# Twenty weight slots in two rings, and a reordered front part, in an encoder layer with 32 experts

### What is the reference?

```python
# x: 256 tokens x 1024, mem: 256 x 1024; 32 experts, the best 4 for each token
h = rms_norm(x)
z = h @ w_in                                   # 1024 x 6144
y_a = (rg_lru_bidirectional(conv4(x_rnn)) * gelu(g_rnn)) @ w_rnn_out
y_b = silu(layer_norm(conv31(c_val * sigmoid(c_gate)))) @ w_conf_out
x = x + (gate_a * y_a + gate_b * y_b) @ w_out
k, v = split(rms_norm(mem) @ w_kv)
x = x + softmax((rms_norm(x) @ w_q) @ k.T / 16) @ v @ w_o        # 4 heads
t = rms_norm(x)
top, idx = top_k(t @ router_w + router_b, 4)
for e in range(32):                            # for the tokens that chose e
    g, u = split(t[tok] @ w_up[e] + b_up[e])   # 1024 x 2048
    g, u = minimum(g, 7), clip(u, -7, 7)
    y[tok] += weight * ((u + 1) * g * sigmoid(1.702 * g) @ w_down[e] + b_down[e])
return rms_norm(x + y)
```

### What does the change do?

The expert weights get twenty slots in two rings: sixteen hold chunks of w_up, four those of w_down. Up chunks of a job are loaded when the up chunks two jobs earlier have been used, down chunks when those one job earlier have been used, and the order of the loads is up chunks of job u, then down chunks of job u - 1; the down chunks of the last job are loaded by themselves at the end. Ahead of the loop twenty chunks are loaded. To make room, working tiles of the jobs and of the output are moved.

In the part ahead of the experts the products of v are split as the others are (three products of parts). The first of them is moved ahead of the "ya" products, and one each behind the "wo" products and "sum_x1", so that one of them instead of two is left behind the scores. The last two gate products ("gb", 2 and 3) go ahead of the gates of the second LRU direction. On ScalarE and VectorE the splits, the roots, the squares of x and the small steps for lambda are reordered to match.

```diff
-SLOTS = 16
+UP_SLOTS = 16
+DOWN_SLOTS = DOWN_CHUNKS
+SLOTS = UP_SLOTS + DOWN_SLOTS
 MAIN_SLOTS = 12
-GROUP = SLOTS // 4
+GROUP = 4
+USED_BASE = 32
...
-    + [("ln_mean", 0), ("ga", 3), ("gb", 0), ("ln_var", 0), ("gb", 1)]
-    + [(n, i) for i in range(4) for n in ("ra1", "ri1")] + [("gb", 2), ("gb", 3)]
-    + [("yb", i) for i in range(4)] + [("ya", i) for i in range(4)]
-    + [("wo", i) for i in range(4)] + [("v", 0), ("sum_x1", 0), ("v", 1)]
+    + [("ln_mean", 0), ("ga", 3), ("gb", 0), ("ln_var", 0), ("gb", 1), ("gb", 2), ("gb", 3)]
+    + [(n, i) for i in range(4) for n in ("ra1", "ri1")]
+    + [("yb", i) for i in range(4)] + [("v", 0)] + [("ya", i) for i in range(4)]
+    + [("wo", i) for i in range(4)] + [("v", 1), ("sum_x1", 0), ("v", 2)]
     + [("q", i) for i in range(4)]
-    + [("score", h) for h in range(HEADS)] + [("v", 2), ("v", 3)]
+    + [("score", h) for h in range(HEADS)] + [("v", 3)]
...
-SPLIT = [x for x in CHUNKS if x[0] != "v"]
-SPLIT_AT = {name: i for i, name in enumerate(SPLIT)}
...
+        v_hi = split_tile("v_hi", [P, KT, T], place["ring"] + 8 * CHUNK * 4)
+        v_lo = split_tile("v_lo", [P, KT, T], place["ring"] + 9 * CHUNK * 4)
...
+        gc, uc, act = sig[:, 0], sig[:, 1], sig[:, 1]
...
-        more_slots = [x[:, :, :].rearrange("p k t -> p (k t)")[:, 0:CHUNK] for x in (glu, xr, gl, hT)]
-        expert_slot = ([ring[:, 10, :], ring[:, 11, :], more_slots[2], ring[:, 7, :], ring[:, 8, :], more_slots[1],
-                        more_slots[0], ring[:, 9, :]] + [ring[:, i, :] for i in (3, 4, 0, 5, 1, 6, 2)]
-                       + [more_slots[3]])
-        y_sb = xT[:, :, :].rearrange("p (t k) c -> p t (k c)", t=TT)
-        gfin = cv[:, 0:4, :].rearrange("p k t -> p (k t)")
+        flat = lambda x: x[:, :, :].rearrange("p k t -> p (k t)")[:, 0:CHUNK]
+        places = ([ring[:, 10, :], ring[:, 11, :], flat(gl), ring[:, 7, :], flat(xr), flat(glu), ring[:, 8, :],
+                   ring[:, 9, :], flat(cv), flat(lru_h)] + [ring[:, i, :] for i in (3, 4, 1, 5, 2, 6, 0)]
+                  + [flat(hT), flat(xT), val[:, :, :].rearrange("p m d -> p (m d)")])
+        expert_slot = places[0:UP_CHUNKS] + places[JOB_CHUNKS:SLOTS] + places[UP_CHUNKS:JOB_CHUNKS]
+        y_sb = hT[:, :, :].rearrange("p (t k) c -> p t (k c)", t=TT)
+        gfin = lru_u[:, 4:8, :].rearrange("p k t -> p (k t)")
...
+            def slot_of(u, c):
+                return (UP_CHUNKS * u + c) % UP_SLOTS if c < UP_CHUNKS else UP_SLOTS + c - UP_CHUNKS
+            def load_first(n):
+                e, c = divmod(n, JOB_CHUNKS)
+                load_expert(slice(e, e + 1), c, slot_of(e, c))
...
+            sp.wait_ge(bup_ready, 1)
+            load_first(8)
             wait_product(sp, "v", 3)
+            load_first(6)
             load_first(7)
-            for i, slots in enumerate(((8,), (9, 10), (11, 12), (13, 14, 15))):
-                wait_product(sp, "o", i)
-                for slot in slots:
-                    load_first(slot)
             sp.wait_ge(job_out_ready, 1)
             for half in range(2):
                 sp.dma_start(job_out[CAP * half:CAP * half + NE, :],
                              b_down[:, 512 * half:512 * (half + 1)]).then_inc(bdown_in, 16)
-            def load_chunk(expert, u, c, first_chunk):
-                n = u * JOB_CHUNKS + c
-                sp.wait_ge(chunk_used, first_chunk + n + 1)
-                load_expert(expert, c, n % SLOTS)
-            for n in range(SLOTS, GROUP * JOB_CHUNKS):
-                u, c = divmod(n, JOB_CHUNKS)
-                load_chunk(slice(u, u + 1), u, c, 0)
+            wait_product(sp, "attn", 3)
+            load_first(9)
+            for i, places_free in enumerate(((10,), (11, 12), (13, 14), (15, 16, 17))):
+                wait_product(sp, "o", i)
+                for n in places_free:
+                    load_first(n)
+            wait_product(sp, "logitT")
+            load_first(18)
+            wait_product(sp, "htok", 3)
+            load_first(19)
+            def load_job(up_expert, down_expert, u, first_chunk):
+                for c in range(JOB_CHUNKS):
+                    sp.wait_ge(chunk_used, first_chunk + (USED_BASE + JOB_CHUNKS * (u - 2) + c + 1))
+                    load_expert(up_expert if c < UP_CHUNKS else down_expert, c, slot_of(u, c))
+            for u in (2, 3):
+                load_job(slice(u, u + 1), slice(u - 1, u), u, 0)
...
+                    last_e = sp.snap((e0 + (NE - 1)) & (NE - 1))
+                    last_reg = sp.to_reg(last_e)
                     for u in range(GROUP):
-                        e = sp.snap(e0 + u)
-                        for c in range(JOB_CHUNKS):
-                            load_chunk(bass.ds(e, 1), u, c, first_chunk)
+                        up_e = sp.snap(e0 + u)
+                        down_e = sp.snap(e0 + (u - 1)) if u else last_e
+                        load_job(bass.ds(up_e, 1), bass.ds(down_e, 1), u, first_chunk)
+            all_chunks = sp.snap(rounds * (NE * JOB_CHUNKS))
+            for c in range(UP_CHUNKS, JOB_CHUNKS):
+                sp.wait_ge(chunk_used, all_chunks + (USED_BASE - 2 * JOB_CHUNKS + c + 1))
+                load_expert(slice(NE - 1, NE), c, slot_of(0, c))
...
-            a.wait_ge(lam_abs, 1)
-            a.activation(lam[:, 2], lam_ps[:, 0], ACT.Exp).then_inc(lam_exp, 1)
             for half in range(2):
                 ks = slice(HALF * half, HALF * (half + 1))
                 a.wait_ge(x_in[half], 16)
                 a.activation(lru_a[:, ks, :], xT[:, ks, :], ACT.Square).then_inc(x_sq, 1)
+            a.wait_ge(lam_abs, 1)
+            a.activation(lam[:, 2], lam_ps[:, 0], ACT.Exp).then_inc(lam_exp, 1)
...
+            merge_gate("ga", 3)
             a.wait_ge(centred, 1)
             a.activation(ln_squares, cv[:], ACT.Square).then_inc(ln_sq, 1)
             a.wait_ge(lam_ready, 1)
             lru_tanhs(0)
             lru_exponentials(0)
             lru_powers(0)
+            root(3, stat("ln_var"))
             lru_roots(0)
-            root(3, stat("ln_var"))
-            merge_gate("ga", 3)
-            split_after("ga", 3)
             merge_gate("gb", 0)
-            split_after("gb", 0)
             merge_gate("gb", 1)
             a.wait_ge(ln_ready, 1)
             for m in range(KT):
                 a.activation(cv[:, m, :], cv[:, m, :], ACT.Silu, bias=par[:, m, P_LN_B:P_LN_B + 1],
                              scale=par[:, m, P_LN_G:P_LN_G + 1]).then_inc(swish_ready, 1)
+            merge_gate("gb", 2)
+            merge_gate("gb", 3)
             lru_sigmoids(1, range(4))
             lru_tanhs(1)
             lru_exponentials(1)
             lru_powers(1)
             lru_roots(1)
-            merge_gate("gb", 2)
-            merge_gate("gb", 3)
             split_after("yb", 0)
+            split_after("yb", 1)
             for i in range(4):
                 a.wait_ge(lru_ready, i + 1)
                 a.activation(lru_hi[:, 2 * i:2 * i + 2, :], scan_in[i], ACT.Copy).then_inc(lr_hi, 1)
-            split_after("yb", 1)
             split_after("yb", 2)
             split_after("yb", 3)
-            a.dma_start(gfin, g_final.to_broadcast([P, D])).then_inc(gfin_in, 16)
+            copy_v(0)
...
-            def project(name, i, src, token_major=False, arrives=None):
+            def project_parts(name, i, parts, arrives=None, token_major=False):
+                dst = product_bank(name, i)
                 n = CHUNK_AT[(name, i)]
-                dst = product_bank(name, i)
-                w = pre_slot[n % PRE_SLOTS]
-                pe.wait_ge(pre_loaded[n % PRE_SLOTS], 16 * (n // PRE_SLOTS + 1))
-                for m in range(2):
-                    for k in range(KT):
-                        if arrives and m == 0:
-                            pe.wait_ge(*arrives(k))
-                        if token_major:
-                            lhsT, rhs = src[:, k, m * P:(m + 1) * P], w[:, k, :]
-                        else:
-                            lhsT, rhs = w[:, k, m * P:(m + 1) * P], src[:, k, :]
-                        last = nc.tensor.matmul(dst[:, m * T:(m + 1) * T], lhsT, rhs, start=k == 0, stop=k == KT - 1)
-                last.then_inc(product, 1)
-            def project_parts(name, i, parts, arrives=None):
-                dst = product_bank(name, i)
-                s = SPLIT_AT[(name, i)]
-                b = s % SPLIT_BUFS
+                b = n % SPLIT_BUFS
                 hi, lo = parts
-                n = CHUNK_AT[(name, i)]
                 for k in range(KT):
                     if k % HALF == 0:
-                        pe.wait_ge(w_lo_ready[b], 2 * (s // SPLIT_BUFS) + k // HALF + 1)
+                        pe.wait_ge(w_lo_ready[b], 2 * (n // SPLIT_BUFS) + k // HALF + 1)
                     if arrives:
                         pe.wait_ge(*arrives(k))
                     for m in range(2):
                         cols = slice(m * P, (m + 1) * P)
```

(152 more changed lines are left out.)

8 lines of the change are left out of this document (1 added, 7 removed).

### What does the profiler show before the change?

One profiled execution on the slowest core, in us unless ns is written; L12 is line 12 of the kernel. 1 busy time (PEld: TensorE's weight loads), 2 busy tenths in 40 slices (PEclk: granted clock), 3 DMA queues, 4 the chain that ended last, 5 costly groups with the idle time before them and its releaser, 6 DMA issues.

```text
span 1341.2 us, 17307 instructions
## 1 busy us (share of the span) xinstructions
PE 1244.1 (93%) x6706; PEld 635.7 (47%) x6706; DVE 419.5 (31%) x912; ACT 334.5 (25%) x498; POOL 236.9 (18%) x112
## 2 busy tenths in 40 slices
PE   6999969999989999999999989999999989999996
PEld 6999959999963333333322222322322222223222
DVE  5999978342231211121111111211111112111112
ACT  5545597434321111111111111111111111111111
POOL 4898655935500000000000000000000000000000
PEclk9999989999989999999999999999999999999999
DMA  6665424974459999999999999999999999999996
GB/s 226 162 220 189 157 95 151 342 243 144 155 209 418 418 417 417 417 418 418 418 418 418 418 417 417 417 418 418 418 418 418 418 417 417 417 418 418 418 418 250
DMA packets 132486, 463.42 MB, mean 346 GB/s; under 512 B 12450, under 2 KB 65826, under 8 KB 99554
## 3 DMA queue, kind: packets, MB, share of 16 engines
q1 hardware_dynamic: 132018, 461.66, 87.0%
q10 hardware_dynamic: 432, 1.26, 0.3%
HBM read 461.84 MB, written 1.05 MB: 345 GB/s over the span
## 4 chain that ended last, share of the span: by engine, by line
PE 39%; DMA 23%; SPq 17%; DVE 15%; ACT 4%; issue 2%; POOL 0%; ACTq 0%; DVEq 0%
DMA ring<-in_exp_w_up 22%; SPq L333 17%; PE bank L972 14%; PE bank L993 8%; DVE y_ps L1105 7%; PE bank L764 3%; PE bank L768 3%; PE bank L766 3%; PE bank L745 2%; PE y_ps L939 1%; DVE val L1373 1%; DVE val L1376 1%; DVE val L1370 1%; PE bank L984 1%; PE bank L721 1%
## 5 line engine op out<-in xcount | busy, mean ns | idle before, releaser
L972 PE MATMUL bank<-ring,lru_a 128*64 128x512 f32 x1536 | 356.5, 600 | 44.3 <-DMA ring<-in_exp_w_up 37.1
L449 POOL TENSOR_TENSOR w_lo<-ring,w_hi 128x1024 fp32r<-128x1024 f32 x96 | 231.2, 2437 | 127.7 <-ACT w_hi L467 94.8
L972 PEld LDWEIGHTS bank<-ring,lru_a 128*64 128x64 f32 x1536 | 100.8, 137 | 280.5 <-issue 157.7
L1370 DVE TENSOR_SCALAR val<-bank 128x512 f32<-128x512 f32 x32 | 22.1, 692 | 506.4 <-PE bank L972 506.4
L993 PE MATMUL bank<-ring,lru_a 128*64 128x512 f32 x768 | 174.6, 596 | 0.0
L764 PE MATMUL bank<-x_hi,w_hi 128*128 128x256 f32 x576 | 163.0, 283 | 5.0 <-POOL w_lo L449 3.4
L766 PE MATMUL bank<-x_hi,w_lo 128*128 128x256 f32 x576 | 161.6, 281 | 0.0
L690 ACT ACTIVATE val<-val 128x512 f32<-128x512 f32 x32 | 20.2, 630 | 501.6 <-DVE val L1370 501.6
L764 PEld LDWEIGHTS bank<-x_hi,w_hi 128*128 128x128 f32 x576 | 109.3, 190 | 6.6 <-issue 6.4
L766 PEld LDWEIGHTS bank<-x_hi,w_lo 128*128 128x128 f32 x576 | 108.8, 189 | 0.2
L768 PE MATMUL bank<-h_lo,w_hi 128*128 128x256 f32 x384 | 108.3, 282 | 0.0
(11 more groups left out here) (260 smaller groups left out, 1368.0 us busy)
## 6 DMA issues: line engine op xcount, KB each, us to landing
ring<-in_exp_w_up SPq DMA_DIRECT2D x192, 1024.0 KB, 20.6
ring<-in_exp_w_down SPq DMA_DIRECT2D x96, 1024.0 KB, 25.5
ring<-in_w_in SPq DMA_DIRECT2D x24, 1024.0 KB, 5.2
gl<-in_exp_w_up SPq DMA_DIRECT2D x16, 1024.0 KB, 19.0
xr<-in_exp_w_up SPq DMA_DIRECT2D x16, 1024.0 KB, 18.4
glu<-in_exp_w_up SPq DMA_DIRECT2D x16, 1024.0 KB, 19.6
hT<-in_exp_w_up SPq DMA_DIRECT2D x16, 1024.0 KB, 20.9
ring<-in_xa_w_kv SPq DMA_DIRECT2D x8, 1024.0 KB, 5.5
```

The source lines that it names most:

```text
L449: pool.tensor_tensor(w_lo[:, n % PRE_SLOTS, ks, :], pre_slot[n % PRE_SLOTS][:, ks, :], w_hi[:, b, ks, :], ALU.subtract).then_inc(w_lo_read ...
L972: last = nc.tensor.matmul(dst[CAP * half:CAP * (half + 1), :], xg[:, k % 4, CAP * (k // 4):CAP * (k // 4 + 1)], w[:, col + 512 * half:col ...
```

### What were the times without the change?

| | |
|---|---|
| time, median of 3 runs | 1344.2 us (1342.28 to 1344.67) |
| the profiled execution | 1343.29 us, span 1341.2 us |
| TensorE busy | 1244.1 us (93%) |
| VectorE, ScalarE, GpSimd busy | 419.5, 334.5, 236.9 us |
| read from HBM | 461.84 MB, 345 GB/s over the span |
| the four plain products of v | 128 matmuls, 28.1 us |
| granted TensorE clock, mean | 0.988 |

### What was expected?

The prediction took the job loop as bound by weight transfers, 30.1 us a job against TensorE's 27.0. Its sum was 1344.2 + 5.5 (loop end) - 13 (front part) = 1336.7, given as 1337 us, range 1329 to 1344.

### What happened to the run time?

The edit hardly moved the run time (+0.23%).

| | before | changed |
|---|---|---|
| time, median of 11 runs | 1344.6 us | 1347.25 us (1346.01 to 1349.03) |
| span of the profiled execution | 1341.2 us | 1345.9 us |
| ratio | | 1.0023, interval 1.0015 to 1.0031 |

The prediction said 1337 us, range 1329 to 1344, and faster. The time lies outside the range and on the other side.

A forecast was written before the change was run, and what follows sets the result against it.

The forecast's parts named there:

- The transfers end earlier: Expert job loop: four more chunks preloaded into idle queue time make the last weight byte land 10.0 us earlier.
- The tail eats it: Loop end: TensorE finishes 19.0 us behind the last byte instead of 3.5, +15.5 us, so the end moves +5.5 us.
- The front part gives 13 us: Ahead of the expert loop: three terms of 8, 3 and 2 us save 13 us, all passed on to the loop.
- Squares of x without the wait for lambda: Front part: squares of x no longer wait for lambda, -2 us.
- The gap filled with two gate products: Front part, 150 to 200 us: two gate products and fewer ScalarE splits fill most of TensorE's 10.5 us idle, -8 us.
- The split v products: Front part: four v products at 5.6 against 6.91 us save 5.3, shorter normalisation cover returns about 2.5: -3 us.
- strongest other way: Front part: second LRU direction's later gates make ya wait, front returns almost nothing, 1349 us; chance of slower 0.07.

### Why was the prediction wrong?

**The main cause of the outcome is the order of the loads at the end, and the prediction had it.** The kernel took 1347.25 us against 1344.6, because the up chunks of the last job are loaded ahead of the down chunks of the job before. When the last transfer that TensorE waits for has landed, a whole job of 27.0 us is still to be done. With the last four jobs loaded in the order of use, and nothing else changed, the kernel took 1333.7 us, 13.5 us less (and 10.3 less than the kernel before); with the last job alone, 1344.2 us, 3.1 us less. A job takes 30.1 us by its transfers and 27.0 by TensorE, so each job in the order of use lets TensorE take 3.1 us of the backlog off. Four times 3.1 is 12.4. The 13.5 are a difference of medians of two sets of runs, in which the kernel before differed by 0.6 us; by the ratios to it the gain is 12.6. Whether the order of use through the whole loop would do as well was not run.

**The transfers end earlier: right.** The prediction took 10.0 us for four more chunks loaded ahead. The weights ended 11.6 us earlier, at about 1313.9 us; the loop also began 2.6 us earlier, so 12.6 were to be had.

**The tail eats it: right.** The prediction let the stretch between the last weight byte and the last product grow by 15.5 us. It grew by 16.2, from 4.8 to 21.0 us. Both ends were put too short: the forecast had 3.5 and 19.0 us, the latter because it let the last chunk that TensorE waits for land 10.0 us ahead of the last byte, and it landed 8.0 us ahead.

**The front part gives 13 us: wrong, and this is the step that failed.** It gave 2.6 us at the loop's first matmul (397.0 to 394.4 us). With 2.6 in place of 13 the prediction's own sum, 1344.2 + 5.5 - 2.6, is 1347.1 us. That it meets 1347.25 so closely is in part luck: it makes the end move by 2.9 us, and between the two profiled executions the last product moved by 4.6 (16.2 - 11.6), while the medians moved by 2.65. The three terms of it:

- Squares of x without the wait for lambda, 2 us: right where it was made, TensorE's first wait fell from 9.1 to 6.8 us. What of it reached the loop no run separates.
- The gap filled with two gate products, 8 us: mis-sized. The gap did fill (idle 10.5 to 1.6 us between 150 and 200 us), but the next stretch lost as much (0.9 to 10.5 us idle between 200 and 250 us). With these products put back where they were the kernel took 1350.1 us, so the move was worth 2.8 us, and the loop then began 2.0 us later than in the kernel before: the other two terms, 5 us by the forecast, together gave nothing there. TensorE had been only 2.2 us behind the chain through the second LRU direction (ScalarE's gates, VectorE's scans, then VectorE's reads of the yb products, the first of which frees the bank for TensorE's next product): in the kernel before that first read was done at 237.6 us and TensorE's next products, those of ya, began at 239.8. Whatever TensorE gained beyond that it had to wait, unless the chain moved too. Its gates did come 5.4 us earlier on ScalarE (the tanh at 201.5 instead of 206.9 us), but its end moved by 2.1 us only (the reads began at 234.8 instead of 236.9). The prediction named this as its strongest other way and then counted the chain as if it would follow.
- The split v products, 3 us: not seen at the end. Two things stood against it, which no run tells apart. The split of the memory for v, 5.7 us of VectorE, was put in the middle of that same chain; with it moved behind the chain, and the first v product behind the ya products, the kernel took 1344.2 us, 3.1 us less. And the first v product, meant to cover the wait, could not: four banks held the four yb products until VectorE read them at the end of the chain, so it stood in the same wait (7.1 us) as all behind it. After that wait the granted clock was 0.59 between 235 and 240 us, part of it at 1.2 GHz, and the product took 7.4 us (235.5 to 243.0), not 5.6. Later TensorE waited 3.4 us for GpSimd's split of a q chunk, against 1.1, with 4.3 us idle between 300 and 350 us against 1.5 before.

**A part of the chain's delay was contention that the prediction did not think of.** In the new order GpSimd works on a weight split from 196.0 to 201.1 us, just where VectorE casts the swish: two casts took 4.80 us, against 0.49 before. With that split started after the casts they took 0.47 us and the kernel 1345.7 us, 1.6 us less, a difference at the edge of what the runs resolve. Of the 5.7 us for the memory's split about 2.2 are of the same kind: its cast took 3.43 us beside GpSimd, and 1.21 in the kernel with the gate products put back (where the subtraction behind it was the long one, 4.38 us against 2.29).

How the 2.8, 3.1 and 1.6 us of the three front experiments would add up was not tried; they act on one chain and need not add.

### What carries over to other kernels?

When loads run ahead in another order than use, ask at the end of the program what the consumer still has to do when the last transfer it waits for has landed; a deeper ring gives nothing if that remainder grows as much. Go back to the order of use some jobs before the end: here each such job was worth the difference between a job by transfers and one by compute, 3.1 us. Before counting filled idle time as gain, find the next wait and its slack; here 2.2 us of slack stood behind a gap of 10.5. A product meant as filler needs a free result bank as well as its operands.

### What was not expected of the hardware?

VectorE casts from SBUF to SBUF stood still while GpSimd ran a two-input subtraction on SBUF: 4.80 us for two casts of 128x256 beside it, 0.47 us without it. The addition of two SBUF inputs of 128x512 with its result in PSUM took 1.69 and 2.18 us in the changed kernel where GpSimd worked (2.56 and 2.13 with the memory's split moved behind the chain) and 0.69 us otherwise. It goes both ways: in the kernel that starts GpSimd's split after the casts, GpSimd's 2.5 us instruction took 3.5 us on average in the stretch where VectorE split the memory for v. The Trainium skill (SBUF — State Buffer, "Who interferes with whom") says that VectorE in a two-port mode, which casts can enter, and GpSimd contend for a shared port pair: the first to issue has it for its whole instruction and the other is fully blocked. The trace agrees: each of the two casts took 2.4 us, about as long as one GpSimd instruction (2.5 us). The same section says that a VectorE instruction with two SBUF inputs contends with a GpSimd instruction that reads SBUF; the additions above agree.

The loop held 417 to 419 GB/s with sixteen slots in one ring and with sixteen and four in two rings, though a down chunk now has only four slots to wait for.
